# Expert down weights on a second DMA queue, in a decoder layer with a grouped mixture of experts

### What is the reference?

```python
def run(args):                       # for every block of tokens and its expert e
    xblk, e = args
    return (jax.nn.silu(xblk @ w_gate[e]) * (xblk @ w_up[e])) @ w_down[e]
...
x = layer_norm(ALPHA * x + moe(x) + sigmoid(x @ Wg) * (p @ Wp), g, b)
# w_gate, w_up: (32, 2048, 512); w_down: (32, 512, 2048); Wg: (2048, 2048); Wp: (256, 2048)
```

### What does the change do?

The down weights leave SyncE's program. ScalarE issues both chunks of the next expert on its own DMA queue, after both of its copies of this expert's down product. The semaphore that told SyncE that the first down chunk had been used is gone. The last four experts are written out after ScalarE's loop, so that nothing is fetched after expert 31.

```diff
@@ block.sync
-                def down_weights(e):
-                    for j in range(DN_CHUNKS):
-
-                        if j < DN_CHUNKS - 1:
-                            sp.wait_ge(dn_used, (DN_CHUNKS - 1) * (e - 1) + j + 1)
-                        else:
-                            sp.wait_ge(down_ready, DN_BANKS * e)
-                        rows = wd[e, j * FC * P:(j + 1) * FC * P, :].rearrange("(f p) n -> p f n", p=P)
-                        sp.dma_start(dn[j][:], rows).then_inc(dn_here[j], 16)
...
                 with sp.Fori(0, TURNS - 1) as n:
                     for i in range(1, TT):
                         gate_and_up(TT * n + i)
-                        down_weights(TT * n + i)
                     gate_and_up(TT * n + TT)
                     sp.wait_ge(emb_used, TT * (n + 1))
                     embedding(n + 1)
-                    down_weights(TT * n + TT)
...
@@ block.tensor
-                            if c < DN_CHUNKS - 1:
-                                last.then_inc(dn_used, 1)
@@ block.scalar
+                def down_weights(e):
+                    for j in range(DN_CHUNKS):
+                        rows = wd[e, j * FC * P:(j + 1) * FC * P, :].rearrange("(f p) n -> p f n", p=P)
+                        act.dma_start(dn[j][:], rows).then_inc(dn_here[j], 16)
...
                             act.activation(y_columns(i % 2, b), down[b][:], ACT.Copy).then_inc(y_out_ready, 1)
+                        if not (isinstance(n, int) and e == N_EXP - 1):
+                            down_weights(e + 1)
 
                 turn_of(0)
-                with act.Fori(1, TURNS) as n:
+                with act.Fori(1, TURNS - 1) as n:
                     turn_of(n)
+                turn_of(TURNS - 1)
```

More of the change, by code:

```diff
@@ L1503, in run_moe @@
         hid_ready, sig_ready, half_ready, act_ready = sem("hid_ready"), sem("sig_ready"), sem("half_ready"), sem("act_ready")
-        dn_used, down_ready, y_out_ready = sem("dn_used"), sem("down_ready"), sem("y_out_ready")
+        down_ready, y_out_ready = sem("down_ready"), sem("y_out_ready")
         y_stored = [sem(f"my_stored{i}") for i in range(2)]
@@ L1606, in _ @@
                     embedding(n + 1)
-                    down_weights(TT * n + TT)
                 for i in range(1, TT):
                     gate_and_up(N_EXP - TT + i)
-                    down_weights(N_EXP - TT + i)
                 over = blocks_beyond(sp)
```

### What did one profiled run look like?

How to read it: one execution, slowest core, us unless ns; L and a number is a source line. 1 busy time by engine, 2 the same in 40 slices (tenths; PEclk the granted TensorE clock), 3 DMA queues, 4 the chain that set the end, 5 groups by cost and what they waited for, 6 DMA issues and landing times. The chain is left out here.

```text
span 2083.3 us, 23601 instructions
## 1 busy us (share of the span) xinstructions
PE 1913.8 (92%) x9007; PEld 1215.4 (58%) x9007; DVE 581.0 (28%) x1071; ACT 470.8 (23%) x769; POOL 109.2 (5%) x149
## 2 busy tenths in 40 slices
PE   7999999999999799986999999999989999899882
PEld 6777777877788676873544544444444544445340
DVE  3223335854554265653000000000000000000007
ACT  3223332233433364242111111011111101011113
POOL 0000000100000000000000000000000000000000
PEclk9999999999999999996999999999999999999995
DMA  6333333432333632445999999999999999999965
GB/s 238 101 112 111 111 111 121 141 122 82 110 131 122 223 122 88 162 164 196 388 416 412 421 411 422 421 402 421 399 418 421 406 421 417 408 421 408 420 251 242
DMA packets 139952, 568.55 MB, mean 273 GB/s; under 512 B 19925, under 2 KB 39041, under 8 KB 87681
## 3 DMA queue, kind: packets, MB, share of 16 engines
q1 hardware_dynamic: 122226, 524.91, 63.7%
q0 software_dynamic: 14864, 35.68, 4.7%
q10 hardware_dynamic: 2816, 7.37, 1.0%
HBM read 546.38 MB, written 38.83 MB: 281 GB/s over the span
## 5 line engine op out<-in xcount | busy, mean ns | idle before, releaser
L1524 PE MATMUL mbank<-gu,xT 128*64 128x512 f32 x2048 | 459.8, 603 | 27.6 <-DMA gu<-in_w_up 27.0
L1524 PEld LDWEIGHTS mbank<-gu,xT 128*64 128x64 f32 x2048 | 146.3, 139 | 335.3 <-issue 279.5
L312 PE MATMUL bank<-xhi,whi 128*128 128x512 f32 x704 | 283.4, 403 | 6.1 <-issue 5.1
L312 PE MATMUL bank<-xlo,whi 128*128 128x512 f32 x704 | 275.8, 392 | 0.0
L312 PE MATMUL bank<-xhi,wlo 128*128 128x512 f32 x704 | 275.2, 391 | 0.0
L1637 PE MATMUL mbank<-gain,hT 128*128 128x256 f32 x1024 | 230.3, 384 | 11.0 <-DMA pw<-in_ple_w 11.0
L1538 PE MATMUL mbank<-dn,hid_sb 128*64 128x512 f32 x1024 | 226.8, 595 | 0.0
L1637 PEld LDWEIGHTS mbank<-gain,hT 128*128 128x128 f32 x1024 | 194.4, 192 | 38.2 <-DMA pw<-in_ple_w 12.4
L567 DVE TENSOR_TENSOR wlo<-raw,whi 128x2048 fp32r<-128x2048 f32 x53 | 121.5, 2293 | 179.1 <-ACT whi L424 178.7
L1761 DVE TENSOR_TENSOR act_sig<-mbank,act_sig 128x256 f32<-128x256 f32 x32 | 13.6, 425 | 553.5 <-ACT act_sig L1715 553.5
L312 PEld LDWEIGHTS bank<-xhi,whi 128*128 128x128 f32 x704 | 132.9, 189 | 45.8 <-issue 19.5
(11 more groups left out here) (314 smaller groups left out, 1960.9 us busy)
## 6 DMA issues: line engine op xcount, KB each, us to landing
dn<-in_w_down SPq DMA_DIRECT2D x64, 2048.0 KB, 19.3
gu<-in_w_gate SPq DMA_DIRECT2D x128, 1024.0 KB, 20.3
gu<-in_w_up SPq DMA_DIRECT2D x128, 1024.0 KB, 24.9
raw<-in_w_in SPq DMA_DIRECT2D x52, 1024.0 KB, 5.0
raw<-in_w_out SPq DMA_DIRECT2D x16, 1024.0 KB, 5.2
gain<-in_ple_gate_w SPq DMA_DIRECT2D x8, 2048.0 KB, 20.2
fy<-scratch_yt SPq DMA_DIRECT2D x8, 1024.0 KB, 12.4
scratch_qkT<-stage POOLq DMA_DIRECT2D x16, 256.0 KB, 3.7
```

Source lines behind the costliest of these rows:

```text
L312: last = pe.matmul(acc[t][:], b[:, kk, cut], a[:, kt, :], start=first, stop=final)
L1524: last = pe.matmul(hid[side * CAP:(side + 1) * CAP, :], xT[:, kt, :], gu[j][:, side, kk, :], start=(kt == 0), stop=(kt == DK - 1))
```

### What were the times without the change?

| What | Before |
|---|---|
| Time, median of 3 | 2088.06 us |
| The profiled execution, its own time | 2084.82 us |
| Its span in the profile | 2083.3 us |
| PE busy | 1913.8 us (92%) |
| ACT busy | 470.8 us (23%) |
| DMA packets of SyncE's queue (q1) | 524.91 MB, 63.7% of 16 engines' span |
| DMA packets of GpSimd's queue (q0) | 35.68 MB, 4.7% |
| First and last down-product matmul start | 1006.3 and 2024.4 us |
| PE idle before the hidden products, ended by the `up` weights | 27.0 us |
| PE idle before the embedding's product, ended by its weights `pw` | 11.0 us |
| Granted TensorE clock, mean | 0.968 |

### What happened to the run time?

Run time went up by 0.92%.

| What | Before | After |
|---|---|---|
| Time, median | 2087.62 us (4 runs) | 2106.47 us (4 runs, 2101.83 to 2108.73) |
| Ratio to before | | 1.0092, 95% interval 1.0080 to 1.0104 |
| Profiled execution, its own time | 2084.82 us | 2101.83 us |
| Its span in the profile | 2083.3 us | 2100.3 us |
| First hidden product starts | 980.2 us | 978.5 us |

A forecast was written before the change was run, and what follows sets the result against it. The prediction took DMA bytes to set the expert stage's pace, unchanged by the change. It summed 2088 + 3 + 1 = 2092 us, the 3 us being for later requests at the start, with a range of 2079 to 2108.

The forecast's parts named there:

- DMA bounds the stage and the change moves no bytes: Expert stage: full DMA engines at about 420 GB/s need 32.7 us per expert, TensorE 30.8; the bytes stay the same.
- The later requests cost 3 us at the start, and sharing at the end 0 to 2: Start: a down request 4 us later empties engines about 3 us; end: expert 31's gate and up share, 0 to 2.
- Two queues share the engines evenly, and the embedding's weights land 6 us late: Down weights at half rate take 20 us, just in time; every fourth expert the embedding's weights land some 6 us late.
- Since the engines stay full meanwhile: TensorE's wait at the embedding replaces today's waits, about 5 us per four experts, because the DMA engines stay full.
- An uneven split would starve the embedding and make it about 2108 us: Bad end: uneven sharing starves down or embedding weights, 2 to 3 us more each fourth expert, about 2108 us.
- Two queues keep the engines fuller, about 2078 us: Rival: two queues gain 1% of the 1020 us stage, about 2078 us; faster by over 0.2% had chance 0.2.
- The clock: At the embedding, the longer wait may briefly drop TensorE's clock; no size of its own was given.

### Why the range held, and why the loss was larger than forecast

The forecast was 2092 us, with a range of 2079 to 2108; the time is 2106.47 us, 1.5 us inside the upper end. Slower by over 0.2% had a chance of 0.4. That the range held is in part luck: the sum put 4 us where 19 came.

**Main cause.** With one queue the weights landed in the order in which they were asked for, which is the order in which TensorE needs them (in the trace of the kernel before none landed more than 1 us ahead of one that SyncE had asked for earlier in the stage). With two, the down weights, asked for about 24 us ahead of their use, shared the DMA engines at once with weights that are needed sooner (78 packets beside 79 in 2 us). An expert's own weights leave room for that (no wait for them is left in the trace). In every fourth expert the embedding's 2.4 MB come on top, TensorE waits 8.4 us there and frees no buffer meanwhile, and the DMA engines then run empty for about 1.4 us a turn, which nothing gives back. Three measurements carry this. With one queue and requests just as late the kernel takes 2090.1 us, 4 us more than before. With the embedding's weights fetched for the first turn only, it takes 2046.91 us with two queues and 2041.69 with one: a gap of 5.2 us. With these transfers in every turn the gap is 19. So the loss needs both the second queue and the embedding's transfers. That the lost order makes it is read from the traces; no run shows two queues with the order whole. One that put the down weights back behind the embedding's on SyncE's queue, in every fourth expert alone, took 2126.35 us: the wait at the embedding was gone, but gate and up came late behind them, beside the next down weights on ScalarE's queue.

**DMA bounds the stage and the change moves no bytes.** Right: 568.55 MB before and after, and a DMA share of 1.01 to 1.02 in the windows where nothing waits.

**The later requests cost 3 us at the start, and sharing at the end 0 to 2.** Right. In windows of 1 us around 1010 us the DMA engines lack 3.4 us of work before and 6.8 after. At the end, full engines stop about 15 us before the last down product's last matmul in the kernel before and about 17 after: 2 us.

**Two queues share the engines evenly, and the embedding's weights land 6 us late.** The direction was right; the share wasn't. The packets of the queues were even, not their bytes: in 2 us, 78 packets of the down weights carried 0.64 MB while 79 of the embedding's carried 0.09. From issue to landing the embedding's gate weights took 29.2 us where they had taken 20.2, and the small weight behind them, for which TensorE waits, 30.4 where it had taken 24.3. TensorE waited 8.4 us in each of seven turns.

**"Since the engines stay full meanwhile", that wait replaces today's waits and costs nothing.** This is the step that failed. It does replace them: none is left before the hidden products. But all waits for weights together went from 38.0 to 58.6 us, not from 38 to about the same. The DMA engines do stay full during the wait (a share of 1.02 to 1.09 in the turn shown), but not after it (0.45). In windows of 1 us with a share below 0.8, leaving out the stage's start and end, 9.9 us are missing after and 2.4 before. With the 3.4 us at the start and 2 at the end that is 13 of 18.8 us seen from the DMA side. Most of the rest is a lower rate at a full share: from 1025 us to 20 us before the stage's end, windows with a share of 0.8 or more lack 13.0 us against 420 GB/s after and 8.2 before. With no weights in 1 KB packets, the same sum gives 3.2 us for two queues and 1.0 for one. Seen from TensorE, waits and busy time sum to 18.7.

**An uneven split would starve the embedding and make it about 2108 us.** The forecast named this as its bad end, 2 to 3 us more in each fourth expert. The split was uneven, waits grew by 2.9 us a turn (20.6 us in seven), and the time came there. But a more even split wouldn't have given the 2092: with the embedding's gate weights read as whole rows (pieces of 16 KB, not 1 KB) and its small weight fetched once, no small weight packets were left, and two queues cost 21.4 us more than one (2094.98 against 2073.59 us). The long waits moved from the embedding to the gate and up weights, 43.7 us in seven pieces, where one queue has 29.5 us in 27. In these runs packet size decides which weights are late, and the lost order makes some late.

**Two queues keep the engines fuller, about 2078 us.** They didn't: from 1025 us to 35 us before the stage's end, windows of 1 us with a share of 0.8 or more moved 414 GB/s on average with two queues and 416 with one: the second queue brought no more bandwidth. The 2078 also lies just outside the range stated with it.

**The clock.** Forecast as a possible brief drop. During the 8.8 us wait that began at 1388 us the granted clock fell to 0.50 of full speed (1.00 up to 1392 us, 0.77 from 1392 to 1393, 0.50 from 1393 to 1402), and it stayed there for the start of the embedding's product, which took 9.98 us where it took 7.07 at a granted clock of 1.00. The trace of the kernel before shows the same at the hidden products: after a wait of 2.10 us that began at 1405.5, the clock was 0.50 from 1408 to 1411, and a quarter of the product took 5.35 us where others took 3.65. Over the stage it comes out about even: the hidden products, no longer interrupted, took 12.6 us less and the embedding's 10.7 more.

### What carries over to other kernels?

In this stage, with full DMA engines and every buffer once, the order of the one queue was the schedule: weights landed as asked for, none more than 1 us early, and the kernel with a second queue took 18.9 us more. In a kernel like it, put transfers on one queue in the order of their use, or check for each pair of queues what is needed first while both are busy. Look for the turn that moves more than the others, and work out the landing times there, not for the average turn. And a wait isn't free because the DMA engines are busy through it (here the waits grew by 20.6 us, at a share of 1.02 to 1.09 in the turn shown); ask which transfers will still be under way when it ends.

### What did the runs show of the hardware?

- In the changed kernel three queues at once had 78, 79 and 77 packets in 2 us. With pieces of 16 KB beside pieces of 8 KB the larger ones got the larger share of bytes: from 1376 to 1378 us, in the two-queue kernel with whole-row embedding weights,

```profile
q1 hardware_dynamic: 35, 0.49, 57.6%
q10 hardware_dynamic: 36, 0.29, 35.0%
q0 software_dynamic: 34, 0.11, 13.3%
```

- Behind the embedding's gate weights, in 1 KB packets, the issue of the next transfer is held up: SyncE stood 17.7 us (median) in the issue of `pw` in the kernel before and 24.0 in the turn shown of the kernel after. With whole rows the same issue took 0.38 us. What SyncE asks for next went out late for it: in the kernel before the down weights at 1375.44, after the gate weights at 1357.19. In the kernel after the engines had work left in the turn shown (a share of 1.05 from 1390 to 1391 us). In the kernel before they ran short in three of the seven turns: at the end of the hold, at 1375, 1507 to 1510 and 1773 us, the share fell below 0.8 in windows of 1 us, which is the 2.4 us missing there.
- Nearly alone on the engines, from 1390 to 1394 us of the kernel after, the 1 KB packets moved 357 GB/s, where 420 were moved in the kernel before from 1980 to 2000 us, with 1024 of 1153 packets of 8 KB. Whole rows alone made the kernel before 0.35% faster (the embedding's numbers are then others, so this is a measure and no version to use).
